# Value products of even and odd heads in turn in the two column halves of TensorE's array

### Which function is being tuned?

```python
def gqa_attend(q, k_sel, v_sel, valid):
    s = jnp.einsum('btngd,btknd->btngk', qg, k_sel.astype(jnp.float32)) * (HEAD_DIM ** -0.5)
    s = jnp.where(valid[:, :, None, None, :], s, -jnp.inf)
    p = jax.nn.softmax(s, axis=-1)
    o = jnp.einsum('btngk,btknd->btngd', p, v_sel.astype(jnp.float32))
```

### Which lines change?

The plan puts both `pv` events of a pair of heads into one step, the odd step `s` at which the odd head's `pv` stood before; even steps have none. On PE the even event only waits for `o_done`, and the odd event issues the products of both heads, page by page in turn: even head's page, odd head's page, and so on, then the two products with `dg`. The waits for `PT` and `dg` are for the odd head alone, which comes last in both. The orders of ACT, DVE and SP are the same as before.

```diff
-            now, one, two = [units[i] if 0 <= i < len(units) else None for i in (s, s - 1, s - 2)]
+            now, one = [units[i] if 0 <= i < len(units) else None for i in (s, s - 1)]
...
-            pv = [("pv", *two)] if two else []
+            pv = [("pv", *units[i]) for i in (s - 3, s - 2)] if s > 2 and s % 2 else []
...
             def attend(b, r):
-                g, (rows, tile) = group(b), q_rows(r)
+                g, tile = group(b), q_rows(r)[1]
...
-                pe.wait_ge(pt_done, n("ptr", b, r, len(page_groups(b)) - 1))
                 if r % 2 == 0:
                     wait(pe, o_done, n("o", b, r + 1) - 1)
+                    return
+                pe.wait_ge(pt_done, n("ptr", b, r, len(page_groups(b)) - 1))
+                pe.wait_ge(dg_done, n("dg", b, r))
                 c0 = 256 * (tile % 2)
                 for j in range(b + 1):
-                    mm(ps[rows, 7, c0:c0 + 128], V[:, j, rows], PT[g][r % 2][:, j, :], start=j == 0, stop=j == b)
-                pe.wait_ge(dg_done, n("dg", b, r))
-                mm(ps[rows, 7, c0 + 128:c0 + 256], ones[:, 0:64], dg[:, r % 2, :], start=True, stop=True).then_inc(pv_done, 1)
+                    for h in range(2):
+                        rows = q_rows(r - 1 + h)[0]
+                        mm(ps[rows, 7, c0:c0 + 128], V[:, j, rows], PT[g][h][:, j, :], start=j == 0, stop=j == b)
+                for h in range(2):
+                    rows = q_rows(r - 1 + h)[0]
+                    mm(ps[rows, 7, c0 + 128:c0 + 256], ones[:, 0:64], dg[:, h, :], start=True, stop=True).then_inc(pv_done, 1)
```

### What did one profiled run look like?

How to read it: one execution, slowest core, us unless ns; L and a number is a source line. 1 busy time by engine, 2 the same in 40 slices (tenths; PEclk the granted TensorE clock), 3 DMA queues, 4 the chain that set the end, 5 groups by cost and what they waited for, 6 DMA issues and landing times.

```text
span 2615.3 us, 40607 instructions
## 1 busy us (share of the span) xinstructions
PE 2472.2 (95%) x15070; PEld 2199.2 (84%) x15070; DVE 1227.4 (47%) x3124; ACT 1134.5 (43%) x1888; POOL 996.5 (38%) x515
## 2 busy tenths in 40 slices
PE   6999999999999898999999988899999999999998
PEld 6999999869777787777886888889999888888887
DVE  4232233627774545543546677674333323322344
ACT  4222323644634443555454545675553323322432
POOL 5334334323644444322543332222224545544441
PEclk9999999999999999999999999999999999999999
DMA  5333332442425454211322221111113232323322
GB/s 174 100 110 123 98 97 81 141 142 66 128 90 165 144 170 145 80 57 49 116 98 83 74 89 49 49 49 57 57 49 113 73 97 97 114 97 97 97 81 77
DMA packets 157126, 253.33 MB, mean 97 GB/s; under 512 B 15105, under 2 KB 101378, under 8 KB 156930
## 3 DMA queue, kind: packets, MB, share of 16 engines
q1 hardware_dynamic: 154240, 247.02, 29.7%
q10 hardware_dynamic: 2690, 3.72, 0.4%
HBM read 240.34 MB, written 18.73 MB: 99 GB/s over the span
## 4 chain that ended last, share of the span: by engine, by line
PE 71%; DVE 11%; ACT 6%; issue 5%; DMA 2%; POOL 2%; DVEq 1%; SPq 1%; ACTq 0%
PE ps L1628 21%; PE ps L1630 20%; PE ps L1629 20%; PE ps L1841 2%; PE ps L1897 2%; PE ps L1763 1%; PE ps L1827 1%; SPq L760 1%; ACT w_hi L886 1%; DVE ps L1161 1%; POOL d_lo L803 1%; ACT L931 1%; DMA pages<-in_vk_pages 1%; DVE s_hits L1441 1%; DVE xnb_f L1144 1%
## 5 line engine op out<-in xcount | busy, mean ns | idle before, releaser
L803 POOL TENSOR_TENSOR w_lo<-raw,w_hi 128x1024 fp32r<-128x1024 f32 x250 | 600.6, 2404 | 964.3 <-ACT w_hi L886 964.3
L1628 PE MATMUL ps<-xna_hi,w_hi 128*128 128x288 f32 x2000 | 602.0, 301 | 14.4 <-DVE xna_lo L1149 4.7
L1630 PE MATMUL ps<-xna_hi,w_lo 128*128 128x288 f32 x2000 | 594.8, 297 | 0.0
L1629 PE MATMUL ps<-xna_lo,w_hi 128*128 128x288 f32 x2000 | 594.7, 297 | 0.0
L1628 PEld LDWEIGHTS ps<-xna_hi,w_hi 128*128 128x128 f32 x2000 | 380.8, 190 | 27.2 <-issue 11.8
L1628 PE MATMUL ps<-xnb_hi,w_hi 128*128 128x512 f32 x1000 | 401.1, 401 | 0.0
L1630 PE MATMUL ps<-xnb_hi,w_lo 128*128 128x512 f32 x1000 | 393.0, 393 | 0.0
L1629 PE MATMUL ps<-xnb_lo,w_hi 128*128 128x512 f32 x1000 | 392.6, 393 | 0.0
L1629 PEld LDWEIGHTS ps<-xna_lo,w_hi 128*128 128x128 f32 x2000 | 380.5, 190 | 0.3
L1630 PEld LDWEIGHTS ps<-xna_hi,w_lo 128*128 128x128 f32 x2000 | 380.3, 190 | 0.0
L803 POOL TENSOR_TENSOR d_lo<-raw,d_hi 128x1024 fp32r<-128x1024 f32 x90 | 218.1, 2424 | 379.6 <-ACT d_hi L886 379.6
(11 more groups left out here) (333 smaller groups left out, 3946.2 us busy)
## 6 DMA issues: line engine op xcount, KB each, us to landing
raw<-in_w_gu SPq DMA_DIRECT2D x176, 512.0 KB, 3.5
raw<-in_w_d SPq DMA_DIRECT2D x88, 512.0 KB, 3.5
raw<-in_w_ring SPq DMA_DIRECT2D x74, 512.0 KB, 3.4
pages<-in_vk_pages SPq DMA_DIRECT2D x256, 128.0 KB, 2.7
idx_flat<-in_idx_pages SPq DMA_DIRECT2D x256, 32.0 KB, 2.4
idxp<-idx_flat SPq DMA_DIRECT2D x8, 1024.0 KB, 5.8
x_spill<-xa SPq DMA_DIRECT2D x4, 576.0 KB, 8.8
xa<-x_spill SPq DMA_DIRECT2D x4, 576.0 KB, 4.5
```

The costliest lines, as they stand in the source:

```text
L803: g_.tensor_tensor(lo[slot][:, :, :], raw[l % 2][:, :, :], hi[slot][:, :, :].bitcast(f32), ALU.subtract).then_inc(lo_done, 1)
L1628: mm(out, shi, mhi, start=first, stop=False)
L1629: mm(out, shi, mlo, start=False, stop=False)
L1630: return mm(out, slo, mhi, start=False, stop=last)
```

### How long did it take before?

| what | value |
|---|---|
| median of 3 runs | 2614.73 us (2614.14 to 2619.77) |
| span of the profiled execution, first to last instruction | 2615.3 us |
| PE busy in it | 2472.2 us (95%) |
| ACT busy | 1134.5 us (43%) |
| DVE busy | 1227.4 us (47%) |
| records of L1841 and L1843 (value and reciprocal products) | 576 and 128 |

### What did the forecast say?

PE, busy 95% of the span, was taken as the bound. Its stream was to shorten by 47.8 us, the path by 41.2; less 3 us, 38 us saved gives 2577 us, range 2563 to 2598 us.

### Faster or slower?

Run time went down by 1.1%.

The changed kernel takes 2587.27 us, median of 4 runs (2585.42 to 2593.97); the kernel before took 2617.25 us beside it (4 runs). The ratio is 0.989, 95% interval 0.988 to 0.991: 30 us faster, where the prediction said 38 us and 2577 us. The same kernel run once more took 2592.81 us against 2618.14 beside it (ratio 0.990, 0.989 to 0.992), 25 us faster. The profiled execution has a span of 2585.6 us, 29.7 us shorter than before. In the changed kernel the value products are L1845 and the products with `dg` L1848.

What follows compares the result with a forecast made beforehand.

Steps and rivals of the forecast that it cites:

- Parts 1 and 2: Value products on PE: two column halves at once, 38.4 us less; 32 bursts for 64 units, 9.4 us less.
- Rivals 4 and 5: Accumulating halves not run together: only 8 us saved, 2607 us (0.02); or each turn costs 0.147 us, 2651 us (0.04).
- Rival 3: Weight loads don't hide: each of 352 pairs takes 0.065 us more, 18 us saved, 2597 us; chance 0.04.
- Rival 2: All PE savings count, 47.8 us, plus the even heads' waits, 6.5 us: 54 us saved, 2560 us; chance 0.12.
- Blocks 6 and 7: L1841's 16.1% of the chain covers all its records' time, so all 17.2 us PE saves there count.
- Part 3: Even head's products move one step later: no new wait, cost nothing; even units' `PT` waits go, 6.5 us.
- The 3 us that the prediction took off: Taken from the 41.2 us path saving, for PE reaching odd heads' waits sooner and a lower PE clock.
- The fractions on the path: Chain share over records' time: 0.91 blocks 0 to 3, 0.85 block 4, 0.44 block 5, all in blocks 6, 7.
- its own signs: Wrong if `PT`, logits or transposes waits, blocks 0 to 5, grow over 10 us, or clock drops in more places.
- rival 1: In blocks 0 to 5 saved PE time becomes waits: 17 to 25 us saved, 2590 to 2598 us; chance 0.17.
- the forecast proper: Whole kernel: 30 to 46 us saved, 2569 to 2585 us; chance 0.61.

Runs made afterwards that it cites:

- moved-only kernel: The changed kernel, but in the odd step all pages of the even head come before all of the odd head: 2614.22 us, ratio 0.998.

### Why was the prediction right in part, and where it failed?

**Parts 1 and 2 hold.** One half's 18 records and two halves' 36 take the same time, 0.109 us a pair, and a burst has one beginning and one end. The bursts' sum fell by 43.9 us, and with 0.15 us of entry and exit for 32 units (4.8 us) this is 48.7 us, or 47.6 without the clock's share, where 47.8 were predicted. No interval for a staggered start shows: a burst of block 7 takes 0.01 us more than a unit did. Rivals 4 and 5 fall with it: halves that sum over pages run beside each other. Rival 3 falls too: it had a burst of block 7 at over 3 us, each load waiting for the other half's product. The Trainium skill ("TensorE: Matmul & The Clock Gate", Part 3) says that weight loads overlap with running matmuls only where the row groups differ; this trace, with both halves on all 128 rows and 2.12 us, disagrees. Rival 2 falls by the stages, which kept 25.9 us where it had all 47.8 and more.

**Blocks 6 and 7 hold.** 16.2 us measured, 17.2 predicted: PE is the bound there (idle for 4.5 us of 162.9), and a share of the chain near the records' whole time said so. After, L1845 has 8.9% of that chain, and 16.1% for L1841 before:

```profile
by line: PE ps L1628 21.0%; PE ps L1630 20.8%; PE ps L1629 20.8%; PE ps L1845 8.9%; PE ps L1827 7.2%; issue 5.1%; PE ps L1814 3.1%; PE ps L1813 3.1%; ACT PT_b L1053 1.8%; ACT L931 1.6%; PE ps L1848 1.1%; ACT L1041 0.9%; DVE Sx_b L1520 0.7%;
```

**Part 3 fails**, at "no new wait arises there: cost nothing, and the cover is PE's own order". It asked only who waits for the products that move, and got that right: the value products wait for 14.2 us (7.4 for `PT_a`, 1.0 for `PT_b` and 5.8 put down to issue), where 12 to 15 were predicted. It did not ask what the moved products themselves covered. At their old place they stood between the logits and the transposes and gave ACT and DVE time; without them PE comes early to three things: the bank of the logits, which DVE must have read, the bank of the transposes, which ACT must have copied, and `xa`. That cost 15 us of idle time in blocks 0 to 5, shown from both sides: with the former amount of work all in the odd steps the new waits stay, with half of it back in the even steps they are gone. The 3 us that the prediction took off were meant for the odd heads' waits and the clock, and were a fifth of it.

**The fractions on the path** were the wrong tool in blocks 0 to 5. In blocks 0 to 3 nearly all of PE's time was saved (15.3 of 16.9 us), and waits took 7.5 back; 15.4 us were to count, 7.8 did. In blocks 4 and 5 PE's busy time fell by 9.5 of 13.7 us, the clock accounting for up to 3.4 of what is missing; waits took 7.6 back, and 1.9 were left of the 8.6 forecast. A share of the chain tells what a stage would gain at most if the order stayed as it is; it can't tell what a new order makes wait.

**By its own signs** the forecast failed here: the waits of logits and transposes in blocks 0 to 5 grew by 13.8 us (from 13.4 to 27.2), more than the 10 it allowed, and the clock fell in more places. What came is close to the mild end of rival 1, blocks 4 and 5 keeping next to nothing and blocks 0 to 3 half, with another cause than a PE that is merely faster. The time lies inside the range because the range reached over that rival. That was luck as far as the forecast proper goes: 2587 us is just outside its 2569 to 2585 us, the 30 us saved are its lowest figure and hold 3.8 us from outside the stages, and the repeat, with 25 us, has less. The path was to be 41.2 us shorter, and the three stages are 25.9 us shorter.

**Open:** how far the lower clock is a cause of its own in blocks 4 and 5. Filling the even steps took away both, the waits and the stretches at 0.50, so the runs don't part them there. Its price can be read elsewhere: blocks 0 to 3 have the same program in the change and in the change without search, and the same idle time (19.0 and 19.3 us); the second ran at 0.50 for 13.6 us of them instead of 6.8, and they took 144.5 us instead of 141.3. So 6.8 us more at 0.50 cost about 3 us. Why the clock fell more often in one than in the other, no run shows.

### What carries over to other kernels?

Two float32 products on the two halves of the array's columns, taken in turn, cost PE the time of one here, at 128 rows and 128 columns moved (36 records of a pair in 2.12 us, 18 of one head in 2.11), and turns of two products do as well (2.17 us). When work is moved in an in-order stream, ask not only what it waits for but what the engine reached later because of it: each wait behind the old place loses that cover. And try the order inside a step before and apart from such a change: here value products, transposes, logits gave 0.6% by itself and 1.5% with the change.

### What was not expected of the hardware?

Records of one column half start ahead of records of the other half that stand before them in the program: a record of `dg` started at 1920.01 us, ahead of the last value products from 1920.11 us, and two heads written one after the other took 3.47 us and not 4.08. By the Trainium skill ("TensorE: Matmul & The Clock Gate", Part 3), matmuls start and end in the program's order; these rows differ from that for starts. And a gain in PE's work can be lost to its clock: with one page alone PE ran at 0.50 for 47.8 us of blocks 0 to 5, with all pages for 20.4 us, and blocks 0 to 3 were no shorter (141.9 against 141.3 us). That less work brings the clock down is not shown: with more work for PE than the change has, the moved-only kernel ran at 0.50 for 37.6 us of these blocks and the one with products twice for 34.1.
